# Three 512 KB transfers sent as 119 and 9 rows, and two steps taken earlier among small operations

**Profile.** One profiled execution on the slowest core, in us unless ns is written; L12 is line 12 of the kernel. 1 busy time (PEld: TensorE's weight loads), 2 busy tenths in 40 slices (PEclk: granted clock), 3 DMA queues, 4 the chain that ended last, 5 costly groups with the idle time before them and its releaser, 6 DMA issues.

```text
span 1374.0 us, 17210 instructions
## 1 busy us (share of the span) xinstructions
PE 1320.8 (96%) x7493; PEld 705.1 (51%) x7493; DVE 466.8 (34%) x930; ACT 242.1 (18%) x474; POOL 81.8 (6%) x63
## 2 busy tenths in 40 slices
PE   9989999999999999999999998999999999999896
PEld 5668967669866344343443443434344343434432
DVE  5544463244323333324222233221313322233233
ACT  4352232341112211011110110101011010101112
POOL 0063100034300000000000000000000000000001
PEclk9999999999999999999999999999999999999999
DMA  9433511103775999999999999999999999999994
GB/s 384 171 138 123 166 33 63 56 7 146 234 298 210 371 427 432 432 431 429 430 428 435 429 428 431 429 433 428 432 434 428 430 430 430 433 429 431 424 427 181
DMA packets 46510, 457.88 MB, mean 333 GB/s; under 512 B 12320, under 2 KB 20512, under 8 KB 28384
## 3 DMA queue, kind: packets, MB, share of 16 engines
q1 hardware_dynamic: 46144, 456.48, 79.9%
q10 hardware_dynamic: 288, 0.26, 0.1%
HBM read 452.09 MB, written 4.64 MB: 332 GB/s over the span
## 4 chain that ended last, share of the span: by engine, by line
PE 70%; DMA 25%; DVE 3%; ACT 1%; issue 1%; ACTq 0%; DVEq 0%
PE ps L1298 31%; DMA sb_slots<-in_w_up_dram 17%; PE ps L800 9%; DMA sb_slots<-in_w_down_dram 8%; PE ps L668 4%; PE ps L1269 4%; PE ps L909 4%; PE ps L926 3%; PE ps L1178 3%; PE ps L641 3%; PE ps L1337 2%; DVE sb_h L2431 1%; PE ps L1042 1%; PE ps L1360 1%; DVE sb_xg L2360 1%
## 5 line engine op out<-in xcount | busy, mean ns | idle before, releaser
L1298 PE MATMUL ps<-sb_slots,sb_xg 128*64 128x512 f32 x2044 | 460.3, 603 | 20.1 <-DMA sb_slots<-in_w_up_dram 15.2
L1298 PEld LDWEIGHTS ps<-sb_slots,sb_xg 128*64 128x64 f32 x2044 | 142.7, 138 | 290.9 <-issue 261.1
L1298 PE MATMUL ps<-sb_slots,sb_hidT 128*64 128x512 f32 x992 | 219.3, 594 | 4.7 <-DMA sb_slots<-in_w_down_dram 4.7
L1298 PEld LDWEIGHTS ps<-sb_slots,sb_hidT 128*64 128x64 f32 x992 | 72.5, 137 | 138.2 <-issue 137.1
L2393 DVE TENSOR_TENSOR sb_hg<-ps,sb_biases 128x512 f32<-128x512 f32 x32 | 22.1, 691 | 289.5 <-PE ps L641 289.5
L2431 DVE TENSOR_TENSOR sb_h<-sb_h,ps 128x512 f32<-128x512 f32 x90 | 56.5, 683 | 104.4 <-PE ps L1337 104.3
L1269 PEld LDWEIGHTS ps<-sb_onehot,sb_xn 128*128 128x128 f32 x720 | 81.5, 192 | 12.2 <-issue 12.2
L1269 PE MATMUL ps<-sb_onehot,sb_xn 128*128 128x128 f32 x720 | 84.4, 277 | 0.0
L1803 ACT ACTIVATE sb_g_sb<-ps 128x512 f32<-128x512 f32 x32 | 19.2, 599 | 323.3 <-PE ps L1298 323.3
L2623 POOL TENSOR_TENSOR sb_outb<-sb_h,sb_fw 128x512 f32<-128x512 f32 x3 | 3.8, 1284 | 998.2 <-DVE sb_h L2508 998.2
L1812 ACT ACTIVATE sb_y_hi<-ps,sb_small 128x512 fp32r<-128x512 f32 x31 | 21.3, 688 | 216.1 <-PE ps L1298 216.1
(11 more groups left out here) (387 smaller groups left out, 1398.8 us busy)
## 6 DMA issues: line engine op xcount, KB each, us to landing
sb_slots<-in_w_down_dram SPq DMA_DIRECT2D x26, 4096.0 KB, 31.4
sb_slots<-in_w_gate_dram SPq DMA_DIRECT2D x25, 4096.0 KB, 35.0
sb_slots<-in_w_up_dram SPq DMA_DIRECT2D x17, 4096.0 KB, 34.2
sb_slots<-in_w_up_dram SPq DMA_DIRECT2D x29, 2048.0 KB, 30.3
sb_slots<-in_w_gate_dram SPq DMA_DIRECT2D x13, 2048.0 KB, 15.7
sb_ring<-in_w_cols_dram SPq DMA_DIRECT2D x11, 2048.0 KB, 8.3
sb_slots<-in_w_down_dram SPq DMA_DIRECT2D x9, 2048.0 KB, 34.8
sb_slots<-in_w_down_dram SPq DMA_DIRECT2D x6, 1024.0 KB, 19.6
```

The source lines that it names most:

```text
L1298: last = mm(o, x(k), columns(kind if kind != "up1" or k >= 4 else "up", w, i, j), start=(k == 0), stop=(k == KT8 - 1))
```

**Old kernel.**

- median of 3 runs: 1376.81 us (1376.28 to 1377.53)
- profiled execution, time: 1375.87 us
- profiled execution, span of the profile: 1374.0 us
- PE busy: 1320.8 us (96%)
- DVE, ACT, POOL busy: 466.8, 242.1, 81.8 us
- DMA, mean over the span: 333 GB/s, 457.88 MB
- chain that ended last: PE 70%, DMA 25%, DVE 3%, ACT 1%, issue 1%

**Computes.**

```python
def memory_kv(mem, mem_norm_w, w_mem_kv):
    kv = rmsnorm(mem, mem_norm_w) @ w_mem_kv
    mk, mv = jnp.split(kv, 2, axis=-1)
...
def mem_attend(q, mk, mv):
    s = jnp.einsum('bthd,bmhd->bhtm', q, mk) * (MEM_HEAD_DIM ** -0.5)
    p = jax.nn.softmax(s, axis=-1)
    return jnp.einsum('bhtm,bmhd->bthd', p, mv)

def trunk_layer(x, ...):
    proj = rmsnorm(x, p['norm1_w']) @ p['w_in']
    ...
    g = -jnp.exp(p['dn_A_log']) * jax.nn.softplus(a_logit + p['dn_dt_bias'])
    o, new_dn_state = gated_delta_chunked(q, k, v, g, beta, dn_state)
    ...
    y_mem = mem_attend(mq, mem_k, mem_v)
    merged = (sigmoid(g_dn) * (y_dn @ w_br[...]) + sigmoid(g_sc) * (y_sc @ w_br[...]) + sigmoid(g_mem) * (y_mem @ w_br[...]))
    h = x + merged @ p['w_o']
    h = h + moe(rmsnorm(h, p['norm2_w']), ...)   # router, top 4 of 32 experts, gate/up/down of 1024 x 1024
...
y = rmsnorm(h, final_norm_w)
```

**Patch.** Two weight pieces in the stream (numbers 62 and 116) are sent as three transfers: their first tile of 512 KB as rows 0 to 118 and rows 119 to 127, the other three tiles as before in one. The 512 KB of `fw` are sent as 119 and 9 rows too, and the waits on their semaphore count one transfer more. On ScalarE the copy of the second memory block out of PSUM is placed ahead of an exponential, a logarithm and a sigmoid on 12 columns. On VectorE the third quarter of pair 1 is placed behind the scaling of the first probabilities.

```diff
+        SKEWED = (62, 116)
+        LOW_ROWS = 119
+
         def parts(q):
 
+            if q in SKEWED:
+                return 3
             return 2 if q in (6, 7, 9, 10) else int(signals(q))
...
+            def skewed_half(kind, expert, k, q):
+
+                for t in range(1):
+                    for rows in (slice(0, LOW_ROWS), slice(LOW_ROWS, P)):
+                        dma(slot(q)[rows, 1024 * t:1024 * t + 1024], weights[kind][expert, rows, 4 * k + t, :]).then_inc(piece_in[q % SLOTS], 16)
+                tiles_in(kind, expert, k, q, 1, 4)
...
-                        half(kind, n, k, q + k)
+                        if q + k in SKEWED:
+                            skewed_half(kind, n, k, q + k)
+                        else:
+                            half(kind, n, k, q + k)
...
                 if n == 24:
                     sp_.wait_ge(S["accrd"], 6 * max(BIAS_ROUND))
-                    dma(fw[:, :], A["final_norm_w"].partition_broadcast(P)).then_inc(S["rout_in"], 16)
+                    dma(fw[0:LOW_ROWS, :], A["final_norm_w"].partition_broadcast(LOW_ROWS)).then_inc(S["rout_in"], 16)
+                    dma(fw[LOW_ROWS:P, :], A["final_norm_w"].partition_broadcast(P - LOW_ROWS)).then_inc(S["rout_in"], 16)
...
             f(small[:, 108:112], hb[:, 0:4], ACT.Exp)
+            evacuate(PJ_MEM[1])
             act.wait_ge(S["ab"], 1)
             f(small[:, 128:140], small[:, 112:124], ACT.Exp, scale=-1.0).then_inc(S["abx"], 1)
             act.wait_ge(S["ab"], 2)
             f(small[:, 128:140], small[:, 128:140], ACT.Ln).then_inc(S["abx"], 1)
             f(small[:, 144:156], small[:, 88:100], ACT.Sigmoid).then_inc(S["abx"], 1)
-            evacuate(PJ_MEM[1])
...
+            def second_quarter(p, dst):
+
+                z3, u2 = bank(pair_banks(p)[2])[:, 0:HT], part[:, 1, :]
                 dve.wait_ge(S["zp"], 7 * p + 6)
                 v.tensor_tensor(dst[:, 0, HT:TOK], z3, u2, ALU.add).then_inc(S["ue"], 1)
+
+            def third_quarter(p, dst):
+
+                z2, s1 = bank(pair_banks(p)[1])[:, 0:HT], part[:, 0, :]
                 dve.wait_ge(S["zp"], 7 * p + 7)
                 v.tensor_tensor(dst[:, 1, 0:HT], z2, s1, ALU.add).then_inc(S["ue"], 1)
...
             scores_max(0)
-            other_quarters(1, hT)
+            second_quarter(1, hT)
             scores_scaled(0)
+            third_quarter(1, hT)
...
-            dve.wait_ge(S["rout_in"], 48)
+            dve.wait_ge(S["rout_in"], 64)
...
-            pool.wait_ge(S["rout_in"], 48)
+            pool.wait_ge(S["rout_in"], 64)
```

More of the change, by code:

```diff
@@ L348, in build @@
         PIECES = 6 * E
+        SKEWED = (62, 116)
+        LOW_ROWS = 119
         def parts(q):
+            if q in SKEWED:
+                return 3
             return 2 if q in (6, 7, 9, 10) else int(signals(q))
+        assert not any(is_whole(q) for q in SKEWED)
         LANDED = [16 * sum(parts(p) for p in range(q % SLOTS, q + 1, SLOTS)) for q in range(PIECES)]
@@ L2049, in fourth_quarter, with other_quarters @@
                 v.tensor_tensor(dst[:, 1, HT:TOK], z3, u3, ALU.add).then_inc(S["ue"], 1)
-            def other_quarters(p, dst):
-                z2, z3 = (bank(b)[:, 0:HT] for b in pair_banks(p)[1:])
-                s1, u2 = part[:, 0, :], part[:, 1, :]
+            def second_quarter(p, dst):
+                z3, u2 = bank(pair_banks(p)[2])[:, 0:HT], part[:, 1, :]
                 dve.wait_ge(S["zp"], 7 * p + 6)
                 v.tensor_tensor(dst[:, 0, HT:TOK], z3, u2, ALU.add).then_inc(S["ue"], 1)
+            def third_quarter(p, dst):
+                z2, s1 = bank(pair_banks(p)[1])[:, 0:HT], part[:, 0, :]
                 dve.wait_ge(S["zp"], 7 * p + 7)
                 v.tensor_tensor(dst[:, 1, 0:HT], z2, s1, ALU.add).then_inc(S["ue"], 1)
+            def other_quarters(p, dst):
+                second_quarter(p, dst)
+                third_quarter(p, dst)
             second_sum(0)
```

**After the run.** The kernel now needs 0.62% more time.

The change made the kernel slower: 1385.17 us (1382.13 to 1386.60, 6 runs) against 1376.55 us (6 runs of the kernel before), a ratio of 1.0062 with a 95% interval of 1.0048 to 1.0077. The profiled execution has a span of 1384.4 us.

What follows compares the result with a forecast made beforehand. Until about 450 us the tensor engine sets the pace, then the weight transfers to the end. Predicted: 1376.8 - 4.7 (trunk) - 1.0 (split transfers) = 1371.1 us, range 1368.6 to 1373.8.

Steps and rivals of the forecast that it cites:

- The step that failed: Weight stream: split transfers add no bytes and only shift rows between DMA engines; less uneven finishing gains an estimated 1 us.
- The second memory block: Trunk: with its copy out of PSUM moved up, ending near 87.3 us, TensorE's whole 3.66 us idle time goes.
- The first probabilities: Trunk: scaling them before adding the third quarter saves about 1.0 us of TensorE's 1.25 us wait.
- The sum for the trunk: Trunk: the two TensorE gaps removed, 3.7 + 1.0 = 4.7 us, both in a stage where it only waits.
- an earlier trunk moves the whole stream: Weight stream: it begins as trunk work frees its slots, so stream and end move by the trunk's gain.
- The way that was named to a slower kernel: Three split transfers: 119 rows on few DMA engines cost 3.7 us more, trunk's gain lost: 1380.5 us; slower given 0.03.
- Uneven finishing: Last stretch of the weight stream: 424 against 430 GB/s, 2 us in 150, partly uneven finishing: 1 us gained.

**Why the prediction was wrong.**

**The main cause.** A transfer that fills fewer than all 128 rows slows the whole weight stream while it is under way. With the two earlier steps of the trunk alone, and all rows sent whole, the kernel took 1368.78 us (0.9949 of the time before); with the three row cuts on top it took 1385.17 us (1.0062 of it). Each of the three cuts leaves a hole in which the 16 engines stay busy and move about 200 to 370 GB/s in place of 430, for 8 to 16 us: together 11.4 us of transfer time, in a stage where the transfers set the pace. Cut 64 and 64, the same transfers leave holes worth 11.2 us, and the experts took 11.6 us longer than with whole rows. With 119 and 9 they took 15.1 us longer. That is 3.8 us more than with 120 and 8, and the stream has a longer tail; uneven rows would explain it, but one cut into 119 and 9 alone cost 3.6 us and no more than its hole (4.0 us), so that this smaller part is argued and not shown.

**The step that failed** was the sentence that the split transfers add no bytes and only shift rows between the engines, with an estimate of 1 us gained. In its place the runs showed a loss of 15.1 us. The bytes are indeed the same; the price is in the rate at which all engines move them. That it is the cut of rows, and neither smaller packets nor more transfers, is shown by the kernel that cuts the same transfers by columns: as many transfers, packets of 2 to 8 KB, all 128 rows in each, and 1369.33 us, ratio 0.9952. That it isn't the number 119 is shown by the cuts at 112, 64 and 120, which took 1377.88, 1380.03 and 1379.49 us, 9 to 11 us more than with whole rows. The kernel before had sent the last norm's 512 KB in packets of 4 KB over 128 rows at 0.16 us each with no hole beside them; so its trace already showed packets of 4 KB without a loss, and nothing in that trace priced fewer rows. A term without a row to price it should have widened the range upward.

The Trainium skill does advise against it: DMA: Bandwidth & Descriptors, section "Rules for kernel authors", says of two transfers to the two halves of the partitions that they serialize on the same engines, and to use one transfer of 128 partitions. The trace agrees with the advice and shows more than the rule says: with 64 and 64 rows not only the halves are slow, but all that is in flight beside them (1380.03 against 1368.78 us).

**Why the engines slow one another** is not settled. The trace shows that packets of every size take longer at the same time, also those of transfers of 128 rows (32 KB in up to 2.15 us for 1.22 us), and that for 7.8 us in the first hole no packet of 4 KB or more runs in its usual time. The Trainium skill, in the same page's section "The descriptor swizzle", says that in a transfer of 128 partitions each engine writes through one port of the memory of its own. If rows of a shorter transfer go out by other engines, two engines could meet at one port; that would fit the holes at every place of the cut and their absence with columns. No run here sees a port.

**The second memory block**, copied out ahead of the small operations: a wait of 3.66 us was to go. It went: TensorE continues at 88.09 us without a wait, where it had started at 91.66.

**The first probabilities**, scaled ahead of the third quarter: about 1.0 us of a wait of 1.25 us was to go. All of it went.

**The sum for the trunk** was 4.7 us and too small. With these two steps alone the gain was 0.51% (0.34% to 0.68%), 6.5 us by the medians. In the profiles the first matmul of an expert comes at 449.55 us before and at 442.14 us with the two steps alone, 7.4 us earlier. The two waits make 4.9 us of it. Most of the rest is TensorE's granted clock, a term that the sum did not have. The kernel before shows a mean of 0.97 in the stretches 66 to 124 and 124 to 180 us, and the other shows 1.00 in both. Right behind the 3.66 us wait the same products run slower before (first row) than in the changed kernel, which has 1.00 there (second row):

```profile
93.33 5.47 PE L800 MATMUL ps<-sb_tsum,sb_wsum_first 128*128 128x192 f32 x24
```

```profile
89.39 4.25 PE L818 MATMUL ps<-sb_tsum,sb_wsum_first 128*128 128x192 f32 x24
```

With the eight products ahead of them (1.88 us before, 1.46 us after) that is 1.6 us. In the profiled execution of the changed kernel the second stretch has 0.94, and its first matmul of an expert comes at 444.51 us, so this part of the gain differs from execution to execution, and it was not foreseen. The argument that an earlier trunk moves the whole stream held: the experts took 924.5 us before and 924.8 us behind the shorter trunk.

**The way that was named to a slower kernel** had at most a quarter of it: 119 rows on few engines were to cost 3.7 us, and 119 and 9 rows cost 3.8 us more than 120 and 8. That the sizes are close may be luck, since the cut of one transfer alone shows no such part. It was given 3 in 100 and a lost gain of the trunk, which was not lost; the larger part, 11.4 us by the slowing of all engines, was missing from it.

**Uneven finishing** was put at 1 us of gain and may have been read too small. In the stretch 1200 to 1350 us of the kernel before the mean rate is 424 GB/s for 430, and I made 1 us of it. At the end of that stream the rate falls from 430 GB/s to nothing over 8 to 9 us (1347 to 1356 us), so that the engines stand that far apart. What evening them out would give is not shown by any run here; a cut of rows cost more than it gave.

**What to carry to other kernels.**

In a stage that is bound by the transfers, a cut of a transfer by rows is not free just because the bytes are the same: three of them cost 9 to 15 us here, and the same transfers cut by columns, all 128 rows in each, cost nothing. Time a change of two parts with each part alone: the two steps in the trunk were worth 0.5% and were hidden behind the loss. Where the busy share of the DMA engines stays at 1.00 and the rate falls, look at the time of a packet and not for idle engines.

**What the runs showed of the hardware that was not expected.**

- A transfer of 112, 119, 120 or 64 rows slows the packets that are under way beside it, by up to 1.8 times (2.15 us for 1.22 us with 32 KB), and the stream for 8 to 16 us, although its 512 KB hold only 1.2 us worth of the stream's bytes. The holes last about as long as packets of the cut are being sent: those of 4 KB begin over 8.1, 13.7 and 18.9 us. In the kernel before, with the rows whole, those of the last norm's weights begin over 8.9 us, so the engines do not come to the same transfer at the same time.
- The scaling of 128 x 1024 probabilities took 1.98 us on VectorE before and 1.22 us after, with the same operands. Before, it began at 114.02 us, behind a GpSimd sum that had begun at 113.65; after, it began at 107.93 us, and the GpSimd sum that began at 108.49 took 1.79 us, where most of its kind take 1.27. In both cases the one that began second took longer.
- TensorE's clock fell to the lower of its two levels for short stretches in the trunk of the kernel before (mean 0.97 in two stretches, the first with the 3.66 us wait in it) and in none with the two steps alone and whole rows. The kernel cut by columns has 1.00 and 0.97 in the same two, so that the removal of the wait does not by itself rule them out.
